# All stages of a decoder layer as one program of chains: segment 0 cut to two prompt tiles, the samples moved to the last of four segments

## The chip, the cores and the metric

The kernel runs on one core of one Trainium2 chip. The metric is the device time of one execution in microseconds, from the first to the last instruction. The kernel before took 4164.5 us as the median of three runs (4160.05 to 4170.28).

## The reference

The reference is one step of a decoder layer with two groups of tokens and one set of weights: a prompt of 1024 tokens and eight samples of eight new tokens each. In short, and for each group:

```
mod = silu(c) @ w_ada + b_ada                      # 6 x 1024 columns, one row per sequence
h   = rmsnorm(x) * (1 + scale1) + shift1
z   = h @ w_in                                     # q, k, v (3 x 768), conv B, C, hc (3 x 768), two gates (2 x 1024)
q, k = rope(q), rope(k)                            # 3 groups of 4 heads of 64
o   = three dilated windows (128/1, 512/4, 2048/16), combined by their softmax denominators
zc  = B * conv3(C * hc)                            # causal, width 3
x  += gate1 * ((sig(ga) * (o @ w_attn_o) + sig(gc) * (zc @ w_conv_o)) @ w_o)
h   = rmsnorm(x) * (1 + scale2) + shift2
q   = h @ w_query                                  # 8 heads; scores against 2 x 128 keys, top 16 of 16 x 16
act = h . expert_u[idx]                            # 16 rows of 1024 per head and token
x  += gate2 * sum(softmax * gelu(act) * expert_v[idx])
y   = rmsnorm(x)
```

The prompt attends over itself. A sample attends over its cache of 128, 512 and 1024 rows (keys and values of four heads per group) and its own new rows. The outputs are y of both groups, the new key and value rows, and the last convolution rows. Everything is float32.

## The kernel before

**Tiles, segments, jobs.** The tokens stand in nine tiles of 128 rows: tiles 0 and 1 are prompt, tile 2 (`PS`) holds the 64 sample tokens, tiles 3 to 8 are prompt again. Three tiles form a segment (`SEG = 3`, `SEGS_N = 3`). A job is one tile and one of its eight query heads (`JOBS` = 72): it names 16 experts per token, and for each of the 16 GpSimd gathers one row of `expert_u` and one of `expert_v` per token, that is two DMAs of 128 x 4 KB. The sample tile packs two halves, so that its jobs have 8 rows and not 16. In all there are 1088 rows, so 2176 gathers.

**The experts' loop.** For each job VectorE ranks the scores (`experts`), takes the dot products (`dot`, L2445, one per row) and forms the coefficients; ScalarE spreads a coefficient over a diagonal (`spread`, L2113); TensorE adds the v rows as diagonal products (`weigh`, L1796), and VectorE adds the rest (`add_row`, L2461). `on_vector` says which: 8 of 16 rows for jobs before `WINDOW` = 48, 5 of 16 after. The u rows have a ring of 9 slots, the v rows one of 8. GpSimd issues u of one job and v of the job before in turn (L1510, L1520).

**The background.** The other work of segments 1 and 2 runs behind the experts of the segment before, as chains: a chain is a group of matmuls or transposes into one of four PSUM banks. `chain_order` numbers the chains: norm turns, projections (`qkv`) and their turns, convolution, scores, transposes and sums of the attention, mixing, output, second norm, queries. Each engine has a generator over the same order, and `Pace.up_to(limit(s, f))` lets it go on between the rows of job s. `limit` spreads the estimated cost of the chains evenly over the jobs, so that the first query scores of a segment stand three jobs before its experts begin. Weights come in blocks through a ring of three slots (`WB = 3`): SP loads a block when the last chain of the block three back is done. Keys and values of the background's tiles pass through DRAM (`keys_turned`, `value_rows`) and come back as blocks for each pair of heads.

**The front.** Segment 0 has no experts before it. It runs as four stages with a block boundary behind each: `ada` and `norm` (the modulation rows, first norm), `qkv`, `attend` (prompt tiles 0 and 1), `sampled` (the samples' attention over the cache). Then `peer` begins with the convolution, mixing and output of segment 0 as chains without experts beside them, until the query scores of job 2 (`lead`); there the first expert row is gathered.

## Time and profile before

| | us |
|---|---|
| median of three runs | 4164.5 |
| fastest, slowest | 4160.05, 4170.28 |
| profiled execution, its span | 4170.7 |
| first gather of an expert row | 759.7 |

No other time of the profiled execution is shown than its span. Each engine has its own queue and runs its instructions in order; it waits for semaphores. A row of the windows gives for a stretch the busy time of each engine with the number of instructions, the granted share of the TensorE clock, the mean busy share of the 16 DMA engines (packets in flight can overlap, so it can pass 1), and the rate. A row of the lines gives an instruction's place, the tiles that it writes and reads, its count, busy time, mean duration, and what the engine waited for before it.

### The profile page before, as it was taken

What the parts mean: (1) busy time and instruction counts of PE and PEld (TensorE: products, weight loads), DVE (VectorE), ACT (ScalarE), POOL (GpSimd) and SP (SyncE); (2) the same over time, 40 slices, a digit from 0 to 9 for tenths busy, and PEclk for the clock granted to TensorE, in tenths of its full rate; (3) what the DMA queues carried; (4) which work ended last, traced back from release to release, by engine and by line L of the source; (5) the groups of instructions that cost most, each with busy time, mean ns of one, the idle gap of its engine ahead of it and who ended that gap; (6) DMA issues with size and microseconds to landing.
All of it is one profiled execution on the core that took longest, in us unless ns stands there. A gap on an engine that the chain in (4) does not pass through costs nothing. (4 is left out here: it accounts for less than half of the span.)

```text
span 4170.7 us, 34003 instructions
## 1 busy us (share of the span) xinstructions
PE 3273.8 (78%) x9798; PEld 1755.3 (42%) x9798; DVE 2884.2 (69%) x6505; ACT 642.8 (15%) x1771; POOL 2254.4 (54%) x2274
## 2 busy tenths in 40 slices
PE   7978897788888988787888788887778665665666
PEld 1445575654444544455444445444445222222222
DVE  1212111788786778987878877887788778887885
ACT  0020001211013211222100133110112011101010
POOL 0001000566655665465666555765666777776775
PEclk9968998899988999888999788998889988888888
DMA  8234444899998999999999988999999999999998
GB/s 298 84 89 126 111 123 154 318 406 403 392 350 308 325 379 396 346 394 378 398 400 390 348 300 318 390 390 382 390 406 398 409 409 403 407 409 405 398 409 336
DMA packets 580430, 1405.10 MB, mean 337 GB/s; under 512 B 44731, under 2 KB 276347, under 8 KB 580219
## 3 DMA queue, kind: packets, MB, share of 16 engines
q0 software_dynamic: 318496, 1159.28, 71.5%
q1 hardware_dynamic: 226190, 202.74, 15.6%
q10 hardware_dynamic: 35560, 40.91, 2.8%
q8 instruction: 81, 1.33, 0.1%
q14 instruction: 103, 0.84, 0.1%
HBM read 1369.31 MB, written 33.44 MB: 336 GB/s over the span
## 5 line engine op out<-in xcount | busy, mean ns | idle before, releaser
L1796 PE MATMUL peer_psA<-peer_vring,peer_diag 128*128 128x512 f32 x2464 | 1389.0, 703 | 628.3 <-DMA peer_vring<-in_expert_v,peer_idx 479.4
L2445 DVE CUSTOM_DVE_ANT_0 peer_uring<-peer_uring,peer_psH 128x1024 f32<-128x1024 f32 x1088 | 1319.7, 1213 | 358.0 <-DMA peer_uring<-in_expert_u,peer_idx 354.0
L1520 POOL DMA_INDIRECT peer_vring<-in_expert_v,peer_idx x1088 | 1105.7, 1016 | 789.3 <-PE peer_psA L1796 497.2
L1510 POOL DMA_INDIRECT peer_uring<-in_expert_u,peer_idx x1088 | 1109.5, 1020 | 706.4 <-DVE peer_idx L2421 374.7
L1796 PEld LDWEIGHTS peer_psA<-peer_vring,peer_diag 128*128 128x128 f32 x2464 | 508.0, 220 | 1354.2 <-issue 1167.7
L2461 DVE SCALAR_TENSOR_TENSOR peer_acc<-peer_vring,peer_coef,peer_acc 128x1024 f32<-128x1024 f32 x463 | 594.9, 1285 | 80.9 <-DMA peer_vring<-in_expert_v,peer_idx 74.1
L1765 PE MATMUL peer_psB<-peer_w,keep_hT 128*128 128x256 f32 x1152 | 274.6, 394 | 18.7 <-DMA peer_w<-in_w_query 15.9
L1691 PE MATMUL peer_psB<-keep_hT,peer_w 128*128 128x384 f32 (+1 forms) x864 | 277.8, 480 | 1.9 <-DMA peer_w<-in_w_in 1.9
L1709 PE MATMUL peer_psB<-keep_hT,peer_w 128*128 128x384 f32 (+1 forms) x768 | 249.7, 479 | 21.3 <-DMA peer_w<-in_w_attn_o 21.3
L1765 PEld LDWEIGHTS peer_psB<-peer_w,keep_hT 128*128 128x128 f32 x1152 | 228.7, 201 | 77.2 <-issue 28.0
L2158 ACT ACTIVATE peer_g<-peer_g 128x16 f32<-128x16 f32 (+1 forms) x72 | 15.5, 215 | 1458.4 <-DVE peer_g L2475 1458.4
L1691 PEld LDWEIGHTS peer_psB<-keep_hT,peer_w 128*128 128x128 f32 x864 | 169.6, 197 | 115.4 <-issue 23.8
L1709 PEld LDWEIGHTS peer_psB<-keep_hT,peer_w 128*128 128x128 f32 x768 | 150.2, 196 | 122.3 <-DMA peer_w<-in_w_attn_o 23.8
L2113 ACT ACTIVATE peer_diag<-keep_ident,peer_coef 128x128 f32<-128x128 f32 x616 | 187.6, 387 | 54.5 <-DVE peer_coef L2485 53.6
L1588 PE MATMUL peer_psB<-peer_w,keep_hT 128*128 128x384 f32 x576 | 193.5, 490 | 0.0
L1588 PEld LDWEIGHTS peer_psB<-peer_w,keep_hT 128*128 128x128 f32 x576 | 111.2, 194 | 85.8 <-issue 19.9
L1738 PE MATMUL peer_psB<-peer_w,peer_mT 128*128 128x384 f32 (+3 forms) x432 | 132.3, 465 | 2.6 <-DVE peer_mT L2330 2.6
L2241 DVE TENSOR_REDUCE peer_mx<-peer_psB 128x1 f32<-128x512 f32 (+1 forms) x80 | 49.9, 636 | 87.5 <-PE peer_psB L1623 86.9
L1738 PEld LDWEIGHTS peer_psB<-peer_w,peer_mT 128*128 128x128 f32 (+1 forms) x432 | 82.4, 192 | 56.9 <-issue 18.1
L1646 PE MATMUL peer_psB<-peer_w,peer_arena 128*128 128x64 f32 x576 | 87.3, 310 | 20.1 <-ACT peer_arena L1976 20.1
L1623 PE MATMUL peer_psB<-peer_w,peer_mT 64*128 64x512 f32 (+3 forms) x224 | 102.3, 539 | 0.0
L1646 PEld LDWEIGHTS peer_psB<-peer_w,peer_arena 128*128 128x128 f32 x576 | 85.2, 228 | 29.9 <-issue 24.4
(247 smaller groups left out, 2901.6 us busy)
## 6 DMA issues: line engine op xcount, KB each, us to landing
peer_w<-in_w_in SPq DMA_DIRECT2D x102, 512.0 KB, 21.9
peer_w<-in_w_query SPq DMA_DIRECT2D x24, 1024.0 KB, 17.3
peer_w<-in_w_in SPq DMA_DIRECT2D x12, 1536.0 KB, 18.5
peer_uring<-in_expert_u,peer_idx POOLq DMA_INDIRECT x1088, 13.1
peer_vring<-in_expert_v,peer_idx POOLq DMA_INDIRECT x1088, 13.1
peer_w<-in_w_conv_o SPq DMA_DIRECT2D x24, 384.0 KB, 16.6
peer_w<-in_w_o SPq DMA_DIRECT2D x6, 1536.0 KB, 24.5
key_scores<-peer_sc_out ACTq DMA_DIRECT2D x72, 128.0 KB, 6.3
```

The costliest lines, as they stand in the source:

```text
L1510: pool.indirect_dma_start(out=uring[:, r % U, :], out_offset=None, in_=io["expert_u"], in_offset=bass.IndirectOffsetOnAxis(ap=idx[:, s % 4 ...
L1520: pool.indirect_dma_start(out=vring[:, r % V, :], out_offset=None, in_=io["expert_v"], in_offset=bass.IndirectOffsetOnAxis(ap=idx[:, s % 4 ...
L1588: last = pe.matmul(dst[:, 0:WQKV], hT[:, k, i * P:(i + 1) * P], wv[:, k, :], start=(k == 0), stop=(k == DC - 1))
L1646: last = pe.matmul(bank(key_o)[:, 0:HD], pT[:, t_slot[g, it, b] % 2, (at % 4) * P:(at % 4 + 1) * P], vv[:, kb, col:col + HD], start=(at == ...
L1691: last = pe.matmul(dst[:, 0:m], wv[:, k, part, :], hT[:, k, 0:m], start=(k == 0), stop=(k == DC - 1))
L1709: last = pe.matmul(dst[:, 0:m], wv[:, KC_AT[q] + k, :], src[:, k, 0:m], start=(k == 0), stop=(k == KC[q] - 1))
L1738: last = pe.matmul(dst[0:R, 0:e - a], mT[:, k, i * P:i * P + R], wv[:, k, :], start=(k == 0), stop=(k == DC - 1))
L1765: last = pe.matmul(dst[:, 0:KD], hT[:, k, j * P:(j + 1) * P], wv[:, k, :], start=(k == 0), stop=(k == DC - 1))
L1796: last = pe.matmul(psA[:, c * 512:(c + 1) * 512], diag[:, a % DG, :], vring[:, r % V, c * 512:(c + 1) * 512], start=first, stop=False, ski ...
L2113: act.activation(diag[:, a % DG, :], ident[:], ACT.Copy, scale=coef[:, s % 4, k:k + 1]).then_inc(diag_set, 1)
L2445: dve.tensor_tensor_reduce(uring[:, r % U, :], uring[:, r % U, :], psH[:], 1.0, 0.0, ALU.mult, ALU.add, act_[:, k:k + 1]).then_inc(u_used, 1)
L2461: dve.scalar_tensor_tensor(out=acc[:], in0=vring[:, r % V, :], scalar=c, in1=acc[:], op0=ALU.mult, op1=ALU.add).then_inc(v_added, 1)
```

## The change

The four stages of the front are deleted (`ada`, `norm`, `qkv`, `attend`, `sampled`), and all their work becomes chains of `peer`. The sample tile becomes the last one (`PS = 8`), and the nine tiles form four segments: tiles 0 and 1; 2 to 4; 5 and 6; prompt tile 7 and the sample tile. Segment 0 runs all its chains in front of the experts: six chains of modulation, norm turns, projection, convolution, the other ten chains of modulation, attention, mixing, output, queries up to job 2. The samples' attention stands in the chains of segment 3, behind the prompt attention of tile 7, and so runs beside the experts of segment 2. `WINDOW` becomes 56. Semaphores are no longer recycled between stages.

```diff
-PS = 2
-FT = 3
+PS = SEQ // P
+SEG_TILES = ((0, 1), (2, 3, 4), (5, 6), (7, 8))
...
-ADA_W = 512
...
+NADA = 6 * D // WQKV
+ADA_FIRST = -(-2 * D // WQKV)
...
-WINDOW = 48
+WINDOW = 56
 SEG = 3
-SEGS_N = NT // SEG
+SEGS_N = len(SEG_TILES)
...
+def sampled_order():
+
+    order, parts = [], [(pair, j) for pair in range(2) for j in range(3)]
+    for r in range(2):
+        for b in range(4 * r, 4 * r + 4):
+            order += [("kt", b, pair, j) for pair, j in parts] + [("ss", b, j) for j in range(3)]
+        order += [("pt", r, j) for j in range(3)]
+        for q in range(5):
+            if q < 4:
+                order += [("so", 4 * r + q)]
+            if q:
+                order += [("st", 4 * r + q - 1)]
+    return order
...
 def chain_order():
 
     order = [("state",)]
+    order += [("ada", j) for j in range(ADA_FIRST)]
     for g in range(SEGS_N):
-        if g:
-            order += [("nturn", g, i, c) for i in range(SEG) for c in range(2)]
...
+        order += [("nturn", g, i, c) for i in range(size(g)) for c in range(2)]
...
         order += [("conv", g, j, part) for j in range(CT) for part in (1, 2, 0)]
-        if g:
-            n = len(attended())
+        if g == 0:
+            order += [("ada", j) for j in range(ADA_FIRST, NADA)]
+        n = len(attended(g))
+        if n:
             order += [("s", g, 0, b) for b in range(banks_of(g, 0))]
...
+        if g == SG:
+            order += sampled_order()
         order += [("mix", g, j, q) for j in range(DC) for q in range(4)]
...
 def weight_blocks():
 
     order = []
+    order += [("ada", 0, j) for j in range(ADA_FIRST)]
...
+        if g == SG:
+            order += [(name, g, 4 * r + q) for r in range(2) for name in ("ck", "cv") for q in range(4)]
...
-    parts, ready, seen = {"conv": 3, "mix": 4, "k": 3, "v": 3}, {}, [0] * WB
+    parts, ready, seen = {"conv": 3, "mix": 4, "k": 3, "v": 3, "ck": 5, "cv": 5}, {}, [0] * WB
...
-        marks += [(HEADS * SEG * g - 3, number["score", item_of(HEADS * SEG * g)]) for g in range(1, SEGS_N)]
-        marks += [(HEADS * SEG * (SEGS_N - 1) + 3, last_bg)]
+        marks += [(HEADS * T0[g] - 3, number["score", item_of(HEADS * T0[g])]) for g in range(1, SEGS_N)]
+        marks += [(HEADS * T0[SEGS_N - 1] + 3, last_bg)]
...
+                if name in ("ck", "cv"):
+                    d = dst[:, 0:SBLK * 256].rearrange("p (k m) -> p k m", k=SBLK)
+                    load_cache(sp, io, j, 0 if name == "ck" else 1, d, sem)
+                    new = dst[:, SBLK * 256:]
+                    if name == "ck":
+                        sp.dma_start(new[:, 0:6 * NS].rearrange("p (c m) -> p c m", c=6),
+                                     io["kT"][:, :, PS * P:PS * P + NS].rearrange("j p k -> p j k")).then_inc(sem, 16)
+                    else:
+                        sp.dma_start(new[0:NS, 0:AW], io["vd"][PS, 0:NS, :]).then_inc(sem, 16)
+                    return
...
             pool.memset(eps, EPS).then_inc(eps_set, 1)
+            pool.dma_start(mod, io["b_ada"].broadcast_to([NQ, 6 * D])).then_inc(ada_in, 16)
...
+            pool.wait_ge(mod_done, 1)
+            pool.dma_start(io["mod"][:, 0:2 * D], mod[:, 0:2 * D]).then_inc(mod_stored, 16)
...
+            pool.wait_ge(mod_done, 2)
+            pool.dma_start(io["mod"][:, 2 * D:], mod[:, 2 * D:]).then_inc(mod_stored, 16)
+            pool.wait_ge(mod_stored, 32)
...
+            def modulate(j):
+                yield number["ada", j]
+                ready(("ada", 0, j))
...
+                for k in range(DC):
+                    last = pe.matmul(dst[0:NQ, 0:WQKV], cT[:, k, :], wv[:, k, :], start=(k == 0), stop=(k == DC - 1))
...
+            def attend_samples():
+                for r in range(2):
+                    for q in range(4):
+                        b = 4 * r + q
...
+                        for pair in range(2):
+                            for j in range(3):
+                                key = ("kt", b, pair, j)
+                                yield number[key]
+                                ready(("ck", SG, b))
...
+                        for j, gr in enumerate((1, 2, 0)):
+                            key = ("ss", b, j)
+                            yield number[key]
+                            pe.wait_ge(q_placed, b + 1)
+                            for pair in range(2):
+                                wait_emptied(pe, ("kt", b, pair, j))
...
+            def keep_samples():
...
+                        for pair in range(2):
+                            for j in range(3):
+                                key, m = ("kt", b, pair, j), 512 if j < 2 else P
+                                yield number[key]
+                                wait_filled(act, key)
+                                act.activation(kTc[:, pair, 512 * j:512 * j + m], bank(key)[:, 0:m],
+                                               ACT.Copy).then_inc(out_of(key), 1)
...
+            pe.wait_ge(summed, NT)
+            for c in range(2):
+                for i in range(2):
+                    last = pe.matmul(psA[0:NS, c * 512:(c + 1) * 512], ident[:, i * NS:(i + 1) * NS],
+                                     acc[:, c * 512:(c + 1) * 512], start=(i == 0), stop=(i == 1))
```

In the lines that are left out the chains of segment 0 take the same paths as those of the later segments did, with a tile's own number of rows (64 for the sample tile), loops over `size(g)` tiles and `prompts(g)` prompt tiles, and `T0[g]` as the first tile of a segment. On VectorE `sample_scores` adds the mask to each score bank, takes the maximum and scales; on ScalarE `keep_samples` also places the queries, and copies the turned probabilities and the sums.

## Rows read from the trace of the kernel before

**Rows 1.** The page, busy time of each engine with its share and instructions

```profile
PE 3273.8 (78%) x9798; PEld 1755.3 (42%) x9798; DVE 2884.2 (69%) x6505; ACT 642.8 (15%) x1771; POOL 2254.4 (54%) x2274
```

**Rows 2.** Windows by stage: stretch in us, its length, busy time per engine; columns in line one

```profile
core 0: us, PE busy (x) PEld busy (x) DVE busy (x) ACT busy (x) POOL busy (x), PEclk, DMA share, GB/s
0.00:53.00 53.00, 30.35 (x72) 6.89 (x73) 5.38 (x7) 2.34 (x2) 0.23 (x5) 0.94 0.96 325
...
120.00:225.00 105.00, 101.91 (x325) 53.28 (x325) 19.67 (x48) 8.17 (x19) 3.29 (x6) 0.98 0.25 86
225.00:286.00 61.00, 54.96 (x185) 36.46 (x185) 7.94 (x24) 15.80 (x39) 0.00 (x0) 0.52 0.17 40
286.00:441.00 155.00, 119.57 (x568) 73.19 (x568) 40.58 (x75) 15.29 (x56) 29.78 (x80) 0.84 0.50 126
...
452.00:531.00 79.00, 79.00 (x287) 55.54 (x288) 18.97 (x72) 4.13 (x8) 0.00 (x0) 0.98 0.50 128
531.00:636.00 105.00, 103.95 (x387) 73.04 (x385) 15.09 (x36) 6.99 (x16) 0.00 (x0) 1.00 0.44 120
636.00:702.00 66.00, 47.17 (x160) 28.00 (x160) 15.69 (x22) 7.55 (x14) 0.00 (x0) 0.87 0.38 123
702.00:760.00 58.00, 47.58 (x234) 41.13 (x234) 11.62 (x40) 13.74 (x36) 0.32 (x1) 0.91 0.57 196
760.00:880.00 120.00, 89.43 (x378) 66.15 (x379) 99.32 (x239) 33.56 (x88) 77.30 (x76) 0.87 1.02 394
...
1058.00:1222.00 164.00, 145.72 (x385) 76.32 (x384) 135.75 (x295) 17.23 (x47) 99.97 (x97) 0.93 1.05 391
1222.00:1410.00 188.00, 159.79 (x607) 90.64 (x606) 140.75 (x333) 53.51 (x158) 93.11 (x94) 0.83 0.81 286
...
1655.00:1750.00 95.00, 73.41 (x208) 42.10 (x208) 87.87 (x219) 14.32 (x33) 48.85 (x48) 0.87 0.93 347
...
2349.00:2613.00 264.00, 227.31 (x848) 127.38 (x847) 202.87 (x469) 77.71 (x230) 143.23 (x143) 0.82 0.85 310
...
3450.00:3785.00 335.00, 201.24 (x349) 71.85 (x348) 274.55 (x634) 35.70 (x119) 251.53 (x256) 0.87 1.02 407
3785.00:4171.00 386.00, 240.34 (x416) 88.06 (x414) 290.64 (x620) 41.67 (x133) 267.76 (x272) 0.85 0.98 385
```

**Rows 3.** Line L1510, gather of u: ns min/median/max, first and last start in us

```profile
L1510 POOL DMA_INDIRECT peer_uring<-in_expert_u,peer_idx x1088: 932/937/1998, 759.7 to 4120.8; - x182
```

**Rows 4.** Lines by shape, 0 to 800 us: busy us, mean ns, idle before

```profile
L1765 PE MATMUL peer_psB<-peer_w,keep_hT 128*128 128x256 f32 x241 | 59.2, 402 | 11.1 <-DMA peer_w<-in_w_query 10.0 <-issue 1.1
...
L201 PE MATMUL ada_psM<-modulation_more,modulation_cT 128*9 128x512 f32 x32 | 13.9, 592 | 0.0
```

**Rows 5.** Lines of 41 to 80 us, same columns

```profile
L376 DVE RECIPROCAL norm_rs<-norm_rt 128x1 f32<-128x1 f32 x2 | 0.3, 152 | 23.4 <-DMA norm_shift<-mod_rows 23.4
```

**Rows 6.** DMA issues: count, KB each, median us to landing

```profile
peer_w<-in_w_in SPq DMA_DIRECT2D x102, 512.0 KB, 21.9
peer_w<-in_w_query SPq DMA_DIRECT2D x24, 1024.0 KB, 17.3
...
front_ring<-in_cache SPq DMA_DIRECT2D x8, 512.0 KB, 6.2
```

**Rows 7.** The page, DMA queues: packets, MB, share of sixteen engines

```profile
q1 hardware_dynamic: 226190, 202.74, 15.6%
```

**Rows 8.** Windows of 50 us with line L1510 alone: busy us (count), clock, DMA, GB/s

```profile
1100.00:1150.00 50.00, 15.57 (x17) 0.96 1.05 390
...
3700.00:3750.00 50.00, 18.84 (x20) 0.86 1.03 409
```

**Rows 9.** Window from the first gather to segment 1's first query scores

```profile
760.00:1750.00 990.00, 831.42 (x2556) 464.40 (x2556) 803.10 (x1834) 180.59 (x474) 600.85 (x584) 0.90 0.98 369
```

**Rows 10.** Lines of 760 to 1750 us: busy us, mean ns, idle before

```profile
L1796 PE MATMUL peer_psA<-peer_vring,peer_diag 128*128 128x512 f32 x564 | 305.8, 678 | 98.6 <-ACT peer_diag L2113 50.0 <-DMA peer_vring<-in_expert_v,peer_idx 43.2 <-issue 5.3
...
L2461 DVE SCALAR_TENSOR_TENSOR peer_acc<-peer_vring,peer_coef,peer_acc 128x1024 f32<-128x1024 f32 x139 | 178.4, 1283 | 20.0 <-DMA peer_vring<-in_expert_v,peer_idx 19.4
```

More of the change, by code:

```diff
@@ L1020 @@
 JOBS = NT * HEADS
-WINDOW = 48
+WINDOW = 56
 SEG = 3
-SEGS_N = NT // SEG
+SEGS_N = len(SEG_TILES)
+T0 = tuple(tiles[0] for tiles in SEG_TILES) + (NT,)
 NB = 4
@@ L1027, with size, prompts, place @@
 QC = 3 * AW // WQKV
+def size(g):
+    return len(SEG_TILES[g])
+def prompts(g):
+    return sum(t != PS for t in SEG_TILES[g])
 def cols(g):
-    return SEG * P if g else PS * P + NS
+    return prompts(g) * P + (size(g) - prompts(g)) * NS
+def place(t):
+    return next((g, t - T0[g]) for g in range(SEGS_N) if t < T0[g + 1])
+SG, SI = place(PS)
 def width(s):
@@ L1107, in chain_order @@
             order += [("tail", c) for c in range(2)]
-        first, n = g * SEG * HEADS, SEG * HEADS
+        first, n = T0[g] * HEADS, size(g) * HEADS
         for i in range(n + 2):
-            if i == 2:
-                order += [("turn", g, SEG - 1, c) for c in range(2)]
+            if i == size(g) - 1:
+                order += [("turn", g, size(g) - 1, c) for c in range(2)]
             order += [(name, first + i - lag) for lag, name in enumerate(("project", "turn_q", "score"))
@@ L1240, in peer @@
         h2, sc = n.sb("h2", [P, D]), n.sb("sc", [P, 2, K2])
+        early_u, early_v = (ring[:].rearrange("p r m -> p (r m)") for ring in (uring, vring))
+        mod, gains = early_u[0:NQ, 0:6 * D], early_u[0:NQ, 6 * D:8 * D].rearrange("p (i m) -> p i m", i=2)
+        c_row, sig, silu = (early_v[0:NQ, i * D:(i + 1) * D] for i in range(3))
+        maskf = early_v[:, 3 * D:3 * D + NMASK * P]
+        cT = early_v[:, 5 * D:5 * D + DC * NQ].rearrange("p (c m) -> p c m", m=NQ)
         diag = n.sb("diag", [P, DG, P])
@@ L1565, in norm_turns @@
             def norm_turns(g):
-                for i in range(SEG):
+                for i in range(size(g)):
+                    R = rows_of(T0[g] + i)
                     for c in range(2):
@@ L1727, in project_out @@
             def project_out(g):
-                for i in range(SEG):
-                    R = rows_of(SEG * g + i)
+                for i in range(size(g)):
+                    R = rows_of(T0[g] + i)
                     for c, (a, e) in enumerate(OUT_COLS):
@@ L1799, in weigh @@
                 last.then_inc(v_weighed, 1)
+            pe.wait_ge(ident_in, 16)
+            pe.wait_ge(silu_done, 1)
+            for k in range(DC):
+                last = pe.transpose(psA[:, 512 + k * NQ:512 + (k + 1) * NQ], silu[:, k * P:(k + 1) * P], ident[0:NQ, 0:NQ])
+            last.then_inc(c_turned, 1)
             pe.wait_ge(const_in, 32)
@@ L2031, in keep_queries @@
             def keep_queries(g):
-                first, count = g * SEG * HEADS, SEG * HEADS
+                first, count = T0[g] * HEADS, size(g) * HEADS
+                norms = {norm_at(g + 1, i) + 3: i for i in range(size(g + 1))} if g + 1 < SEGS_N else {}
                 for i in range(count + 2):
-                    if g + 1 < SEGS_N and i in (8, 13, 18):
-                        yield from norm_root(g + 1, (i - 8) // 5)
-                    if i == 2:
-                        yield from keep_turned(g, SEG - 1)
+                    if i in norms:
+                        yield from norm_root(g + 1, norms[i])
+                    if i == size(g) - 1:
+                        yield from keep_turned(g, size(g) - 1)
                     if i < count:
@@ L2190, in background, with add_mod @@
                             yield from shift_tile(g, i - 1)
-                    yield from shift_tile(g, SEG - 1)
+                    yield from shift_tile(g, size(g) - 1)
+            def add_mod(j):
+                key, lo, hi = ("ada", j), j * WQKV, (j + 1) * WQKV
+                yield number[key]
+                wait_filled(dve, key)
+                dve.tensor_tensor(mod[:, lo:hi], bank(key)[0:NQ, 0:WQKV], mod[:, lo:hi], ALU.add).then_inc(out_of(key), 1)
+                if j not in (ADA_FIRST - 1, NADA - 1):
+                    return
+                for j2 in range(max(0, j - NB + 1), j + 1):
+                    wait_emptied(dve, ("ada", j2))
+                i, at = (0, D) if j < NADA - 1 else (1, 4 * D)
+                dve.scalar_tensor_tensor(out=mod[:, at:at + D], in0=mod[:, at:at + D], scalar=1.0, in1=gains[:, i, :],
+                                         op0=ALU.add, op1=ALU.mult).then_inc(mod_done, 1)
```

1430 lines of the change are left out of this document (479 added, 951 removed).

## Prediction

> **What bounds the kernel now.** I read the busy line of the page first [rows 1]: no engine is busy for more than 78% of the span, so the bound has to be looked for stage by stage. The windows by stage [rows 2] split the span in two. Until 759.7 us, where the first expert row is gathered [rows 3], TensorE is the busy engine and the DMA engines stand at 0.17 to 0.64 of their time between 53 and 702 us, but for the 11 us at 441. After it the DMA share is 1.02 to 1.05 in nearly every window, which I read as full, since it is 1.02 where gathers run almost alone (3450:3785). Two kinds of window fall out: attention (0.81 at 1222:1410, 0.85 at 2349:2613) and the output stage (0.93 at 1655:1750). Share times length summed over the 17 windows from 760 on is 3394 us; at a full share of 1.04 that is 3263 us of the 3411, so 148 us are holes, and the two attention windows hold 90 of them. So two things make up the time: a front of 760 us that gathers nothing, and a stretch of 3411 us that is transfer-bound but for 148 us. The profile shows no time of its execution beside its span of 4170.7; I sum against that span and take off 6 us at the end for the median of 4164.5.
>
> **The change, part by part: the front.** Segment 0 loses the sample tile, and the four separate stages become chains. In the new order:
> - The first modulation chain waits behind three weight blocks of 1.5 MB and the small constants: 4.7 MB at the 325 GB/s of 0:53 [rows 2] is 14.5 us, with issue about 20 (now 12).
> - Six chains of 16 matmuls. 512 columns cost 13.9/32 = 0.434 us [rows 4], so 384 cost 0.326 and a chain 5.2: 31 us, to 51.
> - Store of the rows, their broadcast load, norm, turn: VectorE idles 23.4 us for these rows now [rows 5], with a block boundary in it and a norm of 3 us after it. I take 26, to 77. The other ten modulation chains used to hide this; they now stand later, so nothing covers it.
> - Projection: 105 us for 18 chains [rows 2], 12 now: 70, to 147.
> - Convolution at 256 columns: 288 matmuls at 59.2/241 = 0.246 us [rows 4]: 71, to 218 (79 now).
> - Ten modulation chains: 52, to 270.
> - Attention of two tiles: 61 us now [rows 2]; as chains over four shared banks I take 65, to 335. Its keys now pass through DRAM, hidden under the convolution and modulation chains (123 us).
> - Mixing: 384 matmuls at 0.246: 94, to 429 (105 now).
> - Output, second norm, first queries, first ranking: 66 + 58 us now [rows 2]. One tile less of output chains and two query items less (the lead ends at item 4, not 6) make it 104.
> The sample attention's 155 us [rows 2] go. First gather at about 535, against 759.7: 225 us gained. Bounds: 500 if attention overlaps better and the round trip of the rows takes 12 us; 575 if each stage loses some 5 us to the ring of three weight slots.
>
> **The gather stretch: bytes.** The 1088 rows and their 2176 gathers stay. One more segment runs behind the experts (three, not two), so all weights are read once more there: conv 6 x 3 x 512 KB, projection 6 x 1536, mix 8 x 1536, output 4096, queries 8 x 1024 KB, together 44.0 MB [rows 6]. SP's queue moved 202.74 MB in 15.6% of the span [rows 7], 651 us, so 312 GB/s: 141 us. The samples' cache moves in from the front: 16 times 1152 KB, two masks, and the new rows once per sample, 23 MB: 74 us. The key and value blocks reach 5, 7 and 8 tiles instead of 5 and 8: 7 tiles of 768 KB, 18 us. One more set of modulation rows (5 x 512 KB): 8 us. Sum 241, or 235 at the full share of 1.03 to 1.04. Nothing hides it: in full windows each byte is paid for.
>
> How it is paid for: the background's loads take gathers away. With gathers alone 20 u rows are issued in 50 us, beside the convolution 17 [rows 8]. The Trainium skill (DMA: Bandwidth & Descriptors, Queues, rings and completion order) says that a DMA engine takes turns among the queues that have work; by it no load waits for a hole, and the added 241 us are paid whenever gathers are queued. Had loads a lower rank, they could go into the 148 us of holes first, and 93 would be left. The rows lean to the page.
>
> **The gather stretch: holes.** The same prompt tiles (2 to 7) attend behind the experts: 24 items of 12 + 8 + 4 instead of 12 + 12, so I leave their 90 us. Four things are added.
> - Segment 1 has three tiles as before, but must be ready by job 13, after 208 rows instead of 296. Now that stretch (760:1750) has TensorE busy 831 of 990 us [rows 9], 306 of them for 141 weighed rows, 2.17 each [rows 10]. After: 525 + 100 x 2.17 = 742 us of TensorE. Transfers: 584 gathers now [rows 9], 408 then, at 335/256 = 1.31 us (windows 3450:3785) or 1.28 at the best; 990 x 0.98/1.04 = 933 less 584 x 1.28 leaves 185 for the rest, so 523 + 185 = 708. TensorE and transfers are then equally long, where now they are 831 against 933. In the mixed windows TensorE reaches 146 of 164 us, 0.89 [rows 2]; 742 at 0.89 is 834, which is 126 over the transfers, where the stretch now lies 57 over. That is up to 70 more; I take 45. (WINDOW = 56 gives VectorE 32 more rows to add, 504 instead of 472. At 3450:3785 it is 275 of 335 us busy with 39 additions; 25 more of 1.29 us [rows 10] make 92%, still under the transfers, so I cost it at nothing.)
> - Sample attention: 94 chains (48 key turns, 24 scores, 6, 8 and 8). It had TensorE busy 120 of 155 us with the engine to itself. Behind the experts the wait for each turned key block falls on ScalarE, in whose queue stand the diagonals, the score loads and the gelu; on TensorE each chain stands ahead of weighed rows; these free the eight v slots that GpSimd waits for, as in the prompt's attention, where the share is 0.81 to 0.85. On SP the 16 cache loads stand ahead of the mix weights; on GpSimd the 32 value-cache loads go away, and the modulation stores that now stand ahead of its first gather are done by 275 us. But the cache loads use what is left of the share there. From 0 (all filled) to 45 (a fifth of some 230 us): I take 20.
> - A third output stage and change of segment: 10, like the 95 and 92 us windows now.
> - The sample tile ends the program, and its 64 rows then pay for eight rankings with no background beside them: between 0 and 20; with the fold of the halves, and what the middle saves, I leave it at 0.
> Holes: +75, so the stretch is 3411 + 235 + 75 = 3721.
>
> **Sum.** 535 + 3721 = 4256 in the profile, 4250 as median: 2% slower. The two large terms nearly cancel (225 gained, 235 paid), so the sign hangs on the holes.
>
> **Rivals.**
> - A, the holes shrink: the cache and weight loads run in the attention windows, where a fifth of the share is free, and the denser background fills others. Half of the 148 us used: 535 + 3411 + 235 - 74 - 6 = 4101, faster. It decides from 22 us of holes less. For it: the cache loads fall where the share is lowest. Against it: the ring has three slots, so a load is issued only when a chain three blocks back is done; while the attention chains wait, the next stage's loads wait with them, as now at a share of 0.81 [rows 2].
> - B, they cancel: holes as now, 4175, within 0.3% or at its edge.
> - C, TensorE becomes the bound in segments 0 and 2 (both have 256 rows to hide a whole segment under): 70 in the first, about 60 in the other with its 120 us of sample attention, 30 for the end and change: 535 + 3411 + 235 + 160 - 6 = 4335.
> - D, the front is not cut as said: the ring of three slots starves the chains, which now need 1.5 MB in every 11 us, 143 GB/s, where 120 to 128 GB/s were moved at 452:636. At 620 for the front: 4335. Against it: the share there is only 0.44 to 0.50.
>
> **How the numbers follow.** The forecast (4250, own range 4200 to 4300) has 0.5, A 0.2, B 0.1, C 0.15, D 0.05. Faster by over 0.3%, which is about what a measurement of this kernel can tell, is A: 0.2; the same is B: 0.1; slower 0.7. The range leaves out the far ends of A and C: from 4135 (front 510, holes 15 less) to 4340 (front 560, holes 140 more).
>
> **What would show it.** First gather near 535, right between 500 and 575. SP's queue at about 270 MB with some 56,000 to 70,000 packets more. Gathering from there to the end for 3.65 to 3.8 ms at a share of 1.02 to 1.05 outside attention. Segment 1's first expert row some 960 us after the first gather; TensorE over 0.85 busy in that stretch. Wrong are the holes if the share stays at 1.03 through the sample attention; wrong is the byte term if gathers with a background go on at 17 in 50 us and the stretch is still under 3.6 ms; wrong is the front if the first gather lies past 600.

## The result and the profile after

The changed kernel takes 4210.0 us (median of four runs, 4200.0 to 4223.5) against 4167.4 for the kernel before beside it: a ratio of 1.0103 (95% interval 1.008 to 1.0126), so 1.0% slower. The profiled execution has a span of 4198.1 us, 27 more than before; it was the fastest of the four, so the trace holds 27 of the 43 us by which the medians differ. 4250 was forecast, in a range of 4135 to 4340.

First the line of the first gather, which cuts the span in two (as in [rows 3]).

```profile
L863 POOL DMA_INDIRECT peer_uring<-in_expert_u,peer_idx x1088: 939/949/1997, 505.2 to 4161.8; - x182
```

The front is 254.5 us shorter than before, so the stretch of gathers, 3693 us instead of 3411, is 282 longer. The page of the kernel after shows nothing new in its busy line and 67.7 MB more on SP's queue (as in [rows 1, 7]):

```profile
PE 3225.8 (77%) x10406; PEld 1874.8 (45%) x10406; DVE 2904.5 (69%) x6586; ACT 672.7 (16%) x1872; POOL 2252.7 (54%) x2189
...
q1 hardware_dynamic: 319524, 270.46, 20.5%
```

What tells where the 282 us are is the view of the DMA queues, cut to the stretch of gathers: packets, MB, and the share of the sixteen engines' time that the packets took. Before (759.7 to 4170.7 us), then after (505.2 to 4198.1); q0 carries the gathers, q1 is SP's queue, q10 ScalarE's.

```profile
q0 software_dynamic: 313344, 1140.99, 85.6%
q1 hardware_dynamic: 141716, 116.39, 10.5%
q10 hardware_dynamic: 33976, 38.68, 3.2%
```

```profile
q0 software_dynamic: 313344, 1140.99, 79.9%
q1 hardware_dynamic: 236348, 191.71, 16.4%
q10 hardware_dynamic: 36008, 40.58, 3.2%
```

A share times the stretch is the time that the packets took: before 2920 + 358 + 109 = 3387 of 3411 us, after 2951 + 606 + 118 = 3674 of 3693. The 75.3 MB more on q1 cost 248 us, the same gathers 31 more, q10 9 more: 287 in all (the shares are rounded to 0.1%, which is about 2 us for each queue). What is left over, stretch less packets, goes from 24 to 18 us. So the whole lengthening in this trace is transfers, and the holes, the time by which the DMA engines fall short of full, did not grow in sum. (What is left is not the sum of the holes: elsewhere packets overlap, to a share of 1.05, and cover some.)

The windows by stage (as in [rows 2]; the columns are in the first line):

```profile
core 0: us, PE busy (x) PEld busy (x) DVE busy (x) ACT busy (x) POOL busy (x), PEclk, DMA share, GB/s
0.00:28.00 28.00, 2.73 (x17) 2.03 (x18) 1.51 (x3) 2.92 (x5) 2.04 (x8) 1.00 0.84 232
...
61.00:86.00 25.00, 3.42 (x15) 3.02 (x16) 7.25 (x8) 2.83 (x6) 3.17 (x4) 0.59 0.44 153
86.00:152.00 66.00, 66.00 (x219) 39.61 (x218) 13.16 (x32) 6.31 (x13) 0.00 (x0) 0.98 0.46 147
152.00:214.00 62.00, 62.00 (x288) 54.49 (x287) 12.24 (x36) 4.08 (x8) 0.00 (x0) 1.00 0.55 158
214.00:266.00 52.00, 52.00 (x163) 14.67 (x161) 7.15 (x15) 0.00 (x0) 0.00 (x0) 1.00 0.79 257
266.00:332.00 66.00, 54.07 (x185) 35.80 (x185) 13.38 (x46) 16.95 (x55) 0.52 (x1) 0.53 0.24 62
332.00:417.00 85.00, 84.52 (x385) 73.87 (x384) 9.67 (x23) 7.72 (x18) 0.00 (x0) 0.98 0.53 149
...
841.00:1018.00 177.00, 153.78 (x575) 94.30 (x576) 118.05 (x284) 52.51 (x151) 63.34 (x64) 0.78 0.68 231
1018.00:1199.00 181.00, 173.86 (x490) 94.50 (x489) 124.33 (x267) 29.29 (x61) 103.04 (x102) 0.97 1.01 363
...
1932.00:2139.00 207.00, 162.86 (x599) 87.80 (x597) 184.01 (x425) 52.27 (x160) 142.17 (x134) 0.85 0.99 379
2844.00:2933.00 89.00, 77.19 (x279) 43.17 (x278) 57.58 (x138) 24.58 (x69) 37.10 (x36) 0.75 0.90 309
2933.00:3260.00 327.00, 214.07 (x745) 110.82 (x744) 227.98 (x483) 66.24 (x222) 184.33 (x176) 0.82 1.04 354
```

In the front TensorE is busy for 0.82 to 1.00 of each stage shown, but for the first 28 us, in which it waits for constants, and the 25 us at 61, where the modulation rows go through DRAM and back. Behind the first gather one window is worse than any before: the prompts' attention of segment 1 (841:1018) has a share of 0.68; against 1.04 that loses (1.04 - 0.68) x 177 = 64 us, where the same twelve items lost 43 before (0.81 over 188 us, [rows 2]). The attention of segment 2 (1932:2139, eight items) loses 10, that of segment 3 (2844:2933, four) 12. The samples' attention (2933:3260) loses nothing.

To just before the first queries of segment 1 (as in [rows 9, 10]) TensorE is busy 0.90 of the time, and it has weighed 92 rows (368 records, four a row):

```profile
505.00:1278.00 773.00, 698.75 (x2220) 406.29 (x2220) 558.38 (x1276) 140.75 (x369) 409.80 (x401) 0.91 0.93 339
```

```profile
L1251 PE MATMUL peer_psA<-peer_vring,peer_diag 128*128 128x512 f32 x368 | 191.8, 657 | 29.8 <-ACT peer_diag L1649 26.6 <-issue 3.2
```

### The profile page after: what moved, and what is told of

Its sections match the earlier page's. It is cut to its first block and busy times, and to the rows that moved or that the text cites. A ratio compares the mean times of both kernels' runs of the same rounds, so it can differ in the third digit from the quotient of the medians.

```text
span 4198.1 us, 35790 instructions
## 1 busy us (share of the span) xinstructions
PE 3225.8 (77%) x10406; PEld 1874.8 (45%) x10406; DVE 2904.5 (69%) x6586; ACT 672.7 (16%) x1872; POOL 2252.7 (54%) x2189
## 5 line engine op out<-in xcount | busy, mean ns | idle before, releaser
L1251 PE MATMUL peer_psA<-peer_vring,peer_diag 128*128 128x512 f32 x2336 | 1327.8, 706 | 575.2 <-DMA peer_vring<-in_expert_v,peer_idx 382.5
L1143 PE MATMUL peer_psB<-peer_hT,peer_w 128*128 128x256 f32 (+2 forms) x1152 | 282.7, 405 | 33.7 <-DMA peer_w<-in_w_in 33.7
L1220 PE MATMUL peer_psB<-peer_w,peer_hT 128*128 128x256 f32 x1152 | 280.6, 400 | 30.0 <-DMA peer_w<-in_w_query 22.8
L1036 PE MATMUL peer_psB<-peer_w,peer_hT 128*128 128x384 f32 (+1 forms) x864 | 294.3, 496 | 0.0
L1164 PE MATMUL peer_psB<-peer_hT,peer_w 128*128 128x256 f32 (+2 forms) x1024 | 258.7, 408 | 45.5 <-DMA peer_w<-in_w_attn_o 45.5
L1220 PEld LDWEIGHTS peer_psB<-peer_w,peer_hT 128*128 128x128 f32 x1152 | 233.3, 205 | 95.2 <-DMA peer_w<-in_w_query 33.7
L1143 PEld LDWEIGHTS peer_psB<-peer_hT,peer_w 128*128 128x128 f32 x1152 | 221.1, 198 | 108.3 <-DMA peer_w<-in_w_in 37.2
L1164 PEld LDWEIGHTS peer_psB<-peer_hT,peer_w 128*128 128x128 f32 x1024 | 200.3, 202 | 112.5 <-DMA peer_w<-in_w_attn_o 48.2
L1036 PEld LDWEIGHTS peer_psB<-peer_w,peer_hT 128*128 128x128 f32 (+1 forms) x864 | 162.5, 190 | 131.4 <-issue 44.1
L1649 ACT ACTIVATE peer_diag<-peer_ident,peer_coef 128x128 f32<-128x128 f32 x584 | 179.0, 390 | 54.4 <-DVE peer_coef L2073 53.4
L1832 DVE TENSOR_REDUCE peer_mx<-peer_psB 128x1 f32<-128x512 f32 (+2 forms) x92 | 54.7, 623 | 114.7 <-PE peer_psB L1075 114.4
L1075 PE MATMUL peer_psB<-peer_w,peer_mT 64*128 64x256 f32 (+3 forms) x272 | 127.7, 556 | 0.0
```

Source lines behind the costliest of these rows:

```text
L1036: last = pe.matmul(dst[0:R, 0:WQKV], hT[:, k, i * P:i * P + R], wv[:, k, :], start=(k == 0), stop=(k == DC - 1))
L1143: last = pe.matmul(dst[:, 0:m], wv[:, k, part, :], hT[:, k, 0:m], start=(k == 0), stop=(k == DC - 1))
L1164: last = pe.matmul(dst[:, 0:m], wv[:, KC_AT[q] + k, :], src[:, k, 0:m], start=(k == 0), stop=(k == KC[q] - 1))
L1220: last = pe.matmul(dst[:, 0:KD], hT[:, k, j * P:(j + 1) * P], wv[:, k, :], start=(k == 0), stop=(k == DC - 1))
L1251: last = pe.matmul(psA[:, c * 512:(c + 1) * 512], diag[:, a % DG, :], vring[:, r % V, c * 512:(c + 1) * 512], start=first, stop=False, ski ...
L1649: act.activation(diag[:, a % DG, :], ident[:], ACT.Copy, scale=coef[:, s % 4, k:k + 1]).then_inc(diag_set, 1)
```

## The experiments

The theory: the time is the front, plus the time that the packets behind it take, plus holes where the plan packs chains too densely. In the table these columns add up by construction, since the part left over is what remains; only a forecast of a term, made before its run, tests the theory. The rivals: TensorE bounds the stretch of gathers; the chains' latency does; the weights' transfers lie beside the gathers for nothing. In short, for all runs (packets: the shares of the three queues times the stretch, from the view above; profiled execution):

| run | time, us | first gather | stretch | packets | left over |
|---|---|---|---|---|---|
| before | 4167 | 760 | 3411 | 3387 | 24 |
| after | 4210 | 505 | 3693 | 3674 | 18 |
| e1, three equal segments | 4192 | 696 | 3482 | 3489 | -7 |
| e2, three uneven | 4148 | 506 | 3639 | 3526 | 113 |
| e3, an eighth of the weights | 4094 | 505 | 3588 | 3559 | 29 |
| e4, a ninth of the caches | 4151 | 505 | 3644 | 3604 | 40 |
| e5, front filled | 4177 | 477 | 3699 | 3677 | 22 |
| e6, ten rows on VectorE | 4264 | 507 | 3762 | 3675 | 87 |
| e7, e2 with spread attention | 4048 | 507 | 3538 | 3520 | 18 |
| e8, e7 + e5 + ten rows | 4105 | 473 | 3632 | 3519 | 113 |
| e9, e7 + e5 | 4018 | 477 | 3541 | 3527 | 14 |
| e10, after, spread attention | 4160 | 508 | 3646 | 3676 | -29 |
| e11, e9 with six rows | 4058 | 480 | 3576 | 3529 | 46 |
| e12, before, spread attention | 4142 | 768 | 3371 | 3384 | -13 |

**Bytes alone (e3, e4).** e3 loads one of eight k-tiles of every weight block of the last segment, e4 one of nine blocks of each sample's cache.

```
e3: nk = 1 if g == SEGS_N - 1 else DC
    sp.dma_start(dst...[:, 0:nk, :], w_v[:, 0:nk, ...])
e4: in load_cache only   eng.dma_start(dst[:, 8, :], c0[b, :, kv, :])
```

> In the last segment (the eighth prompt tile and the samples) each block of weights brings in only the first of its eight tiles of 128 rows, and the matmuls read what an earlier block left in the others: every instruction of the engines stays, the results of that segment's rows are other numbers. 38 MB of packets go. Theory, bytes: 38 of 44 MB at 141 us, over 1.03, takes 118 us off: 4090 (4080 to 4110), all of it between 2490 and 3640 us, the front unchanged. Rival, the stretch is held by TensorE or by waits inside the chains there: 4200 to 4210, the gathers' rate not changed. Rival, the weights' many small packets cost more than the trace says (contention with the gathers): more than 140 us, below 4070.

> Of each sample's cache of keys and values only one block of nine is brought in (the attention of the samples reads what an earlier block left in the other eight; their results are other numbers): 16.8 MB in packets of 1 KB go, the instructions of the engines stay, and so does the order. Theory, bytes: 16.8 MB at 48 ns per KB on each of 16 engines are 49 us, over 1.03 is 48 us: 4162 (4150 to 4175), between 2930 and 3260 us. Rival, the attention of the samples is bound by the latency of its own chain (turns, sums, softmax, weights between three engines): the cache's transfers are then beside it and the time does not move: 4205 to 4212. Rival, hidden stalls: the blocks' slots come free late and the gathers stand behind them; then more than 49 us, 4140 or less.

Measured 4094.5 (4090.5 to 4094.8), 116 less, and 4150.9 (4144.3 to 4151.9), 59 less. The first is the theory's number; the second run saves 11 us more than the 48 of its theory. The queues of the two, from the first gather on:

```profile
q0 software_dynamic: 313344, 1140.99, 82.4%
q1 hardware_dynamic: 184508, 153.69, 13.5%
```

```profile
q0 software_dynamic: 313344, 1140.99, 80.5%
q1 hardware_dynamic: 219196, 174.93, 15.2%
```

In e4 q1 took 52 us less and the gathers 18 less (0.805 x 3644 = 2933). No instruction of the compute engines went, so neither TensorE nor the latency of the samples' chains holds the time behind segment 3's chains, where both runs take bytes away: there the rivals that give nothing are out. Of segment 1's stretch these runs say nothing.

**Front against bytes (e1, e2).** Both take one reading of the weights away; e1 pays with a third tile in the front, e2 puts four tiles into the last segment.

```
e1: SEG_TILES = ((0, 1, 2), (3, 4, 5), (6, 7, 8))
e2: SEG_TILES = ((0, 1), (2, 3, 4), (5, 6, 7, 8))
    M, WC = 3 * P + NS, DC * WQKV      # hT, mT, zT, oT of 448 columns
    ...
    xf = h2                            # load_x1(t) behind raise_h2(t + 1)
```

> Three segments of three tiles (0 to 2, 3 to 5, 6 to 8 with the samples in the last) instead of four of 2, 3, 2 and 2; nothing else, but that the third tile's rows of the first segment are loaded once the first one's are used up, and VectorE's last step of a job in the side program comes at nine tenths of the job. It trades one term of the sum for the other. Theory, the time is paid in bytes behind full DMA engines and in the front: the front before the first gather grows by about half of its 445 us behind the modulation chains, less what does not depend on the tiles (modulation 52, weights that are read once): from 505 to about 670 us (+165); one reading of the weights (44 MB, 141 us of packets), 3.9 MB of keys and values and 2 MB of modulation rows less, some 50 MB, take 155 to 160 us off the stretch of gathers; sum 4205 to 4220. Rival, the additional reading lies beside the gathers and costs nothing: only the front counts, 4375. Rival, TensorE bounds the stretch of gathers: with one tile's chains (about 150 us of TensorE) gone from the stretch into the front, the stretch falls by as much whatever the bytes, and about 44 MB less would come on top or be hidden: the same 4215, so this run tells only the second theory from the first.

> Three segments of two, three and four tiles (0 and 1; 2 to 4; 5 to 7 and the samples: 448 columns in one pass of the weights). The front stays as it is, and the chains that lie under the gathers have the same arithmetic; what goes is one reading of the weights. To make room, the expert rows' input and the residual rows share a buffer (the residual rows are loaded eight jobs later), the samples' rows for the queries stand in the mixed rows' buffer, and the gate's buffer lies on other dead tiles. Theory, bytes: 44.0 MB of weights, 5.5 MB of keys and values and 2 MB of modulation rows less, about 51 MB: 141 + 17 + 8 us of packets, over 1.03 is 160 us less; the first gather stays at 505; 4210 - 150 (some of it is lost at the transition, where 32 query items instead of 16 stand in six jobs) = 4060, 4030 to 4100. Rival, the transfers are hidden anyway: 4210. Rival, TensorE bounds the longer segments: the four-tile chain in 24 jobs leaves holes of 100 us at its sample attention and its queries, 4150 or more, with the DMA share under 0.9 over 2900 to 3500 us.

e1: 4191.8 (4181.4 to 4196.4; 1.0071 of before, 1.0055 to 1.0088), a little below what was expected, with both terms larger: the front is 191 us longer, the packets took 185 less. The part left over fell by 25, which was not forecast; e1 also has the stop at nine tenths of a job that the next runs have, and no run shows what that alone gives. That the transfers are hidden (4375) is out. e2: 4148.1 (4141.4 to 4159.1; 0.9965 of before, 0.9952 to 0.9977), faster than before but 88 above the forecast. Its packets took 148 us less than after's, as the theory says, but what is left over grew by 95. The largest hole, 82 us ((1.04 - share) x 50, summed), lies where twelve attention items of 13 to 15 key blocks stand; in after the same twelve items lost 10 + 12, so some 60 of the 95 are here:

```profile
1850.00:1900.00 50.00, 44.40 (x185) 26.73 (x187) 38.74 (x86) 14.96 (x43) 20.26 (x21) 0.86 0.62 220
1900.00:1950.00 50.00, 43.57 (x146) 26.40 (x147) 26.07 (x58) 14.52 (x42) 20.47 (x21) 0.72 0.81 287
1950.00:2000.00 50.00, 43.59 (x180) 26.08 (x182) 31.33 (x81) 14.47 (x42) 19.73 (x21) 0.83 0.70 223
2000.00:2050.00 50.00, 35.17 (x92) 18.93 (x94) 28.47 (x60) 16.39 (x43) 11.69 (x11) 0.58 0.40 144
```

**The plan's costs (e7, e10, e12).** A program spreads the chains over the jobs by a cost for each kind. The edit of the costs, in e2's kernel (e7), in the changed one (e10) and in the one before (e12, which has no sample chains):

```
-  "s": 1.2, "o": 1.5, "t": 0.6, "kt": 0.6, "ss": 3.2, "so": 7.5
+  "s": 2.4, "o": 2.0, "t": 1.2, "kt": 0.6, "ss": 2.2, "so": 5.5
```

In all three VectorE's side program also stops at nine tenths of a job, as ScalarE's does; what that alone gives was not run.

> The three uneven segments again (4148), with other costs in the plan that spreads the chains over the jobs: a block of scores 2.4 instead of 1.2, a turn of weights 1.2 instead of 0.6, an output 2.0 instead of 1.5, and for the samples sums 2.2 and 5.5 instead of 3.2 and 7.5. The attention of a segment then gets nearly twice its share of the jobs. In the run with the old costs the DMA share fell to 0.62, 0.81, 0.70 and 0.40 in the four 50 us stretches of 1850 to 2050, where twelve attention items stand, and the time came out 88 us above the 4060 that the bytes gave. Theory, that hole is the plan's: the items are asked for faster than their chain through three engines can run, and the weighings that free the gathers' buffers stand behind them in TensorE's queue; spread, 60 to 90 us come back: 4075 (4055 to 4100), DMA share over 0.9 in every 100 us. Rival, each item costs the gathers the same wherever it stands: the hole gets longer and shallower, 4135 to 4160. Rival, the other chains, which become 10% denser at a TensorE that is 0.9 to 0.97 busy, bound the stretch: 4165 or more.

> The changed kernel (four segments, 4210) with nothing but the other costs in the plan (scores 2.4, turns 1.2, outputs 2.0; the samples' sums 2.2 and 5.5). It asks how much of the change's time is the plan's hole at the first attention behind the front (841 to 1018 us, DMA share 0.68, 61 us lost) and not bytes. Theory: in the three uneven segments the same stretch went from a share of 0.70 to 0.91 and lost 18 us instead of 54; here 30 to 45 us come back, 4170 (4160 to 4185), which is the kernel before to 0.3%; the later stretches, at a share of 0.99 and more, give nothing. Rival, the other stages grow denser and give it back: 4195 to 4215.

> The kernel before, three segments of three tiles with its own front, with the same other costs in its plan (scores 2.4 instead of 1.2, turns 1.2 instead of 0.6, outputs 2.0 instead of 1.5). It is the control for the changed kernel with these costs (4160, 50 us less than the change): is the plan's fault one that the change brought, or one that both have? In the kernel before the gathers' DMA share is 0.81 over 188 us and 0.85 over 262 us while the prompts' attention stands under them, 43 and 50 us below the 1.04 of the stretches beside it. Theory, the same fault in both: 40 to 60 us come back here too, 4115 (4105 to 4130), and at equal plans the change is slower by 1%, as it was. Rival, before has other reasons for these two stretches (latency of the items among 384 rows) and keeps its time: 4155 to 4170, and the change with the mended plan is level with it.

e7: 4048.3 (4037.5 to 4053.0), 100 less than e2 where 60 to 90 were expected. Windows of e7 over the same stretch:

```profile
1850.00:1950.00 100.00, 80.99 (x304) 46.09 (x307) 83.17 (x188) 31.85 (x87) 62.70 (x60) 0.81 0.95 344
1950.00:2050.00 100.00, 83.06 (x332) 47.99 (x334) 88.83 (x206) 29.02 (x85) 65.74 (x66) 0.88 0.98 361
```

e10: 4160.3 (4152.6 to 4166.2; 0.9985 of before, 0.9972 to 0.9998): 50 us come back, and the changed kernel is level with the one before. The window of its segment 1 attention:

```profile
841.00:1018.00 177.00, 151.70 (x586) 87.74 (x585) 140.22 (x322) 55.07 (x154) 106.75 (x105) 0.87 0.91 332
```

e12, the control: 4142.4 (4132.4 to 4147.4; 0.9937 of before, 0.9921 to 0.9953). The fault is in the kernel before as well, but is worth 27 us there, less than the 40 to 60 expected (in the profiled executions the stretch of gathers is 40 us shorter, but the front came out 8 longer): the two stretches of attention rise from 0.81 and 0.85 [rows 2] to

```profile
1222.00:1410.00 188.00, 158.89 (x534) 88.17 (x533) 162.46 (x374) 53.50 (x155) 125.43 (x120) 0.78 0.97 358
...
2348.00:2610.00 262.00, 203.84 (x750) 114.11 (x749) 225.05 (x513) 65.58 (x196) 171.95 (x168) 0.82 0.96 358
```

At equal plans the change is 0.4 to 0.5% slower (4160 to 4142, or 0.9985 to 0.9937) instead of 1.0%: about half of what it lost was the plan, and what remains in the profiled executions is 292 us of packets against 260 of front, less 16 by which the part left over is smaller.

How the hole comes about is seen in what GpSimd waited for in 841 to 1018 us (total, times, longest), first in after, then in e10:

```profile
POOL peer_vring L873 <- PE peer_psA L1251: 82.3, 12, 30.4
POOL peer_uring L863 <- DVE peer_act L2033: 0.6, 2, 0.3
```

```profile
POOL peer_vring L873 <- PE peer_psA L1251: 41.6, 10, 14.8
POOL peer_uring L863 <- DVE peer_act L2033: 0.3, 1, 0.3
```

It stands waiting for a v slot that a weighing on TensorE sets free, and hardly ever for a u slot that VectorE's dots set free. The weighings of the same 177 us, again after, then e10:

```profile
L1251 PE MATMUL peer_psA<-peer_vring,peer_diag 128*128 128x512 f32 x66 | 41.4, 765 | 0.0
```

```profile
L1251 PE MATMUL peer_psA<-peer_vring,peer_diag 128*128 128x512 f32 x104 | 58.2, 697 | 1.8 <-issue 1.8
```

TensorE did not wait in front of a weighing (0.0 us of idle time): the weighings stood in its queue behind the attention's matmuls, which took 129 us of these 177 in after and 101 in e10. While they stand there GpSimd asks for no more rows: 64 u and v rows in after, 105 in e10 (the POOL counts of the two windows). That is the theory recorded for e7, and the other two pairs show the same: with the new costs the wait for v slots falls from 74.5 to 28.5 us in the kernel before (1222 to 1410) and from 81.7 to 37.4 from e2 to e7 (1850 to 2050). VectorE also waits for the attention's scores, 53.5 us in after and 26.7 in e10:

```profile
L1832 DVE TENSOR_REDUCE peer_mx<-peer_psB 128x1 f32<-128x512 f32 (+1 forms) x32 | 20.7, 657 | 53.8 <-PE peer_psB L1075 53.5
```

```profile
L1832 DVE TENSOR_REDUCE peer_mx<-peer_psB 128x1 f32<-128x512 f32 (+1 forms) x27 | 17.0, 648 | 26.9 <-PE peer_psB L1075 26.7
```

That delays the dots behind it, but it is not what GpSimd waited for.

**The front (e5).** The small tables are asked for ahead of the first weight blocks, and four of the ten later modulation chains stand in the 25 us at 61.

```
+ ADA_EARLY = ADA_FIRST + 4
...
- order += [("ada", j) for j in range(ADA_FIRST)]
+ order += [("ada", j) for j in range(ADA_EARLY)]
...
```

> Two edits of the front, in which no gather runs: the small tables (sub_keys, iota, state) are asked for ahead of the first weight blocks, so that TensorE's first wait ends near 14 us instead of 27.7; and four of the ten later modulation chains run right behind the first six, in the 25 us in which TensorE waits for the modulation rows to come back (60.5 to 86). Theory, whatever the front loses or gains goes to the time one for one, because the stretch behind it is bounded by bytes: 13 us and 20 us, the first gather at 472 instead of 505, 4210 - 33 = 4177 (4165 to 4190). Rival, the chains only change places (the rows' round trip or the weight blocks of the next chains come later instead): first gather 490 or later, 4195 to 4210.

4177.3 (4175.7 to 4186.3). The first gather is at 476.8, 28 earlier, and the time 33 lower, which is one for one within the spread of the runs. What each of the two edits gave was not parted.

**Which engine adds the rows (e6, e11), and all together (e8, e9).**

```
e6:  on_vector: (1, 3, 4, 6, 7, 9, 11, 12, 14, 15)  # was 1, 3, ..., 15
e11: on_vector: (2, 4, 7, 9, 12, 14)
```

> In the first 56 jobs VectorE adds ten of sixteen value rows instead of eight, TensorE weighs six: 112 rows, two matmuls of 0.706 us each, are 158 us of TensorE less, and 112 adds of 1.29 us are 144 us of VectorE more. Bytes and front stay. Theory, the stretch is bounded by bytes and TensorE only fills it: 4200 (4190 to 4215), at most the hole of the first background attention (841 to 1018 us, DMA share 0.68) shrinks by 10 to 15 us. Rival, TensorE bounds the stretch (0.88 busy in the first 923 us behind the first gather): 40 to 130 us less, 4080 to 4170. Rival, VectorE is nearly the bound (0.82 busy from 1428 on): slower, 4230 or more.

> All together: three uneven segments, the spread attention, ten of sixteen value rows on VectorE while chains stand under the jobs (the first 43, eight of sixteen gives way to five behind them), and the filled front. If the parts add, 4075 - 33 - 10 = 4032 (4010 to 4080), below both kernels. Rival, VectorE, with two more rows a job and the softmax sums between them, becomes the bound and gives the front's gain back: 4080 to 4120.

> The three uneven segments with the spread attention (4048) and the filled front (4210 to 4177, 33 less), eight of sixteen value rows on VectorE as before. Theory, the parts add where they lie in different stretches: 4048 - 33 = 4015 (4005 to 4030); the 73 us by which the run of all edits stood above its sum are then the two value rows a job on VectorE, as in the run with ten alone (54 more). Rival, the filled front and the spread plan disturb each other at the first gathers (the first tile's jobs start while chains of the second segment want the same buffers): 4040 or more.

> The run of three uneven segments, spread attention and filled front, with six of sixteen value rows on VectorE in the first 56 jobs instead of eight: 112 adds of 1.29 us go from VectorE, 112 weighings of two matmuls go to TensorE (158 us). With ten rows the time rose by 54 though VectorE was busy for 0.71 of the span only: the sums that a chain of attention wants from it stood behind the adds, or VectorE stood waiting for scores with the dots of the gathered rows behind that wait. Theory, the shorter queue of VectorE: 10 to 25 us less than the run it starts from, about 4000. Rival, TensorE, 0.89 to 1.00 busy in the stretches up to 1750 us, becomes the bound there: 30 to 80 us more, 4045 to 4095.

e6: 4263.8 (4261.4 to 4270.3), 54 more; e11: 4058.2 (4051.5 to 4065.7), 40 more than e9's 4017.9 (4013.9 to 4028.7; 0.9645 of before, 0.9619 to 0.9671). e8: 4105.3 (4102.9 to 4106.6). So e7 and e5 add up to within 3 us; e8 differs from e9 only in the rows that VectorE adds (ten up to job 43, five behind it), so its 87 us more are theirs; and eight is the best of the three numbers tried. The price of a weighing was wrong in two expectations: it is four matmul records, 1327.8 / 584 = 2.27 us a row, not two of 0.706. e11 came out as its rival said, and its trace fits it: between 689 and 1860 us TensorE is busy 0.88 to 1.00, and where it is full the gathers fall back a little (first e11, then e9, the same mix chains):

```profile
1010.00:1180.00 170.00, 170.00 (x490) 92.88 (x489) 109.99 (x257) 24.41 (x59) 90.26 (x91) 1.00 0.99 357
```

```profile
1005.00:1170.00 165.00, 164.72 (x485) 91.59 (x484) 118.63 (x263) 24.62 (x56) 99.22 (x96) 1.00 1.05 384
```

That stretch is 5 us longer; the most, 18 us, is lost in 1409 to 1860 us (1391 to 1824 in e9), where TensorE is busy 0.95 and 0.93 of the time. A full TensorE alone does not hold the gathers, as e9's row shows.

Why ten rows cost 54 us is not settled. In e6 the DMA share is lower in the windows of the attention: 0.63 for 0.68 in 841 to 1018 us, 0.95 for 0.99 in 1932 to 2139, 0.96 for 1.04 in 2933 to 3260. VectorE is busy for 0.71 of the span and not the bound in sum. In e6 the weighings stand 300 us behind ScalarE's diagonals instead of 169, and a weighing's record takes 737 ns instead of 706, with the granted clock at 0.827 instead of 0.865. First e6, then after:

```profile
L1251 PE MATMUL peer_psA<-peer_vring,peer_diag 128*128 128x512 f32 x1888 | 1128.8, 737 | 734.6 <-DMA peer_vring<-in_expert_v,peer_idx 427.2 <-ACT peer_diag L1649 299.9 <-issue 7.1
```

```profile
L1251 PE MATMUL peer_psA<-peer_vring,peer_diag 128*128 128x512 f32 x2336 | 1327.8, 706 | 575.2 <-DMA peer_vring<-in_expert_v,peer_idx 382.5 <-ACT peer_diag L1649 169.4 <-issue 22.7
```

That the longer way over VectorE, coefficients and diagonals is the cause fits these rows; the lower clock can be cause or effect. No run parts the two.

## Why the prediction was right, and where it was not

- **The frame held**: slower, the front against bytes at full DMA engines. e3 and e5 measure both terms by themselves at the sizes that the steps gave.
- **The sign and the range owe something to luck.** The prediction says that the sign hangs on the holes; they did not come. Without them its own sum is rival B's 4175, 0.2% over the kernel before. It came out slower because the packets were 52 us dearer than priced (287 for 235) and the front only 30 cheaper (505 for 535). 4210 lies 40 under the forecast and 35 over B.
- **The front** was put at 535 and came at 505. The wait for constants was longer (27.7 for 20) and the rows' round trip as taken (25 for 26). Projection (66 for 70), convolution (62 for 71), mixing (85 for 94) and the output stage to the first ranking (88 for 104) were each cheaper. A matmul of 256 columns was priced by the query chains' row [rows 4], 0.246 us; in the convolution it took 62 / 288 = 0.215.
- **The bytes** were counted right: 241 us of packets forecast for SP's queue, 248 measured. Not forecast were 31 us more for the same gathers, and 9 on ScalarE's queue. Against the packets' time the divisor of 1.03, which took 6 us off, had no place. SP's queue took 93,000 packets more where 56,000 to 70,000 were forecast. By the Trainium skill (DMA: Bandwidth & Descriptors, Queues, rings and completion order) each engine takes turns among the queues with work. The trace agrees: the loads' whole time was added, and the part left over changed by 6 us only.
- **The holes** are the step that failed: +75 forecast, and counted in the prediction's way (length less packets' time / 1.04) they go from 154 to 160 us. Of the +45 in segment 1: 742 us of TensorE were put in front of job 13, at 0.89 busy 834, and 45 of the up to 70 us that this gave was taken. TensorE was 0.90 busy, but there were 699 us of work, since 92 rows and not 100 were weighed by then, at 2.08 and not 2.17 us, and the chains cost 507 and not 525. The stretch to 1278 us fell 82 us short of a share of 1.04 (773 - 773 x 0.93 / 1.04) against 57 before, so 25 of the 45 came. But not because TensorE stops at 0.89: in e10, with the same chains and weighings, the first query scores of segment 1 stand at 1263 us and not at 1309, and TensorE is full beside full transfers:

```profile
1018.00:1199.00 181.00, 180.63 (x533) 100.92 (x532) 132.06 (x290) 26.88 (x59) 106.07 (x103) 1.00 1.04 384
```

  The +20 for the samples' attention were 0: the share is 1.04 through it, which is a sign of wrong holes by the prediction's own list. The cache loads keep the engines full there, and e4 shows that they are what is paid, not the chains' latency. The 90 us left as they were for the prompts' items came out at 64 + 10 + 12 = 86, by the wait that the prediction names (the v slots behind TensorE's chains), but most of it is the plan's: in e10 the shares of the same three stretches are 0.91, 1.02 and 1.05 instead of 0.68, 0.99 and 0.90.
- **The rivals.** B (4175, the holes as now) had the size of the holes right; with the measured bytes and front its sum is 505 + 3411 + 287, less the 6 by which the part left over fell, 4197, which must be the profiled execution's 4198, since it is made of its terms. A's holes did not shrink, and D's front of 620 came at 505. C's condition, TensorE as the bound, fits e11 with 112 rows more on TensorE; for the change no run shows it, and with 112 rows less on TensorE (e6) the time did not fall.

## What to carry to other kernels

Behind a stage that keeps the DMA engines full, price moved work by the bytes that it reads again, and a shorter front by its own length; the two add, and whatever re-reads all weights to cut the front must cut more than one reading costs. Before judging such a change, look at the plan that mixes chains into the main loop: where the DMA share falls under an otherwise full one, see what the engine that issues the transfers waits for, and spread what stands in front of the releasing instruction in its engine's queue. Fewer, unequal segments with the plan mended and the front filled gave 4018, 3.6% under the kernel before, where the change alone gave 1% over it.

## What the runs showed of the hardware that was not expected

- The same 313344 packets of the gathers took 2920 us of the engines' time before and 2951 after. What makes them longer is open: with 16.8 MB of cache rows gone (e4) they took 2933, but with 38 MB of weights gone (e3) 2956, and with one reading of the weights gone (e2) 2962.
- The packets of SP's queue move 116.4 MB in 358 us before (325 GB/s) and 191.7 MB in 606 after (316), those of the gathers 1141 MB in 2951 (387).
- The mean granted clock of TensorE (each mean mixes stretches at 1.00, 2.4 GHz, and at 0.50, 1.2 GHz) went with its share of the rows: 0.827 with six of sixteen rows on it in e6, 0.865 with eight in after; 0.878 with eight in e9, 0.903 with ten in e11. A weighing's record takes 737, 706, 707 and 681 ns. Giving TensorE fewer rows to weigh made each weighing slower.
